# Attention's output product as three float32r products, with weights split early and streamed

**Profiler page.** One profiled execution on the slowest core, in us unless ns is written; L12 is line 12 of the kernel. 1 busy time (PEld: TensorE's weight loads), 2 busy tenths in 40 slices (PEclk: granted clock), 3 DMA queues, 4 the chain that ended last, 5 costly groups with the idle time before them and its releaser, 6 DMA issues. The chain is left out here.

```text
span 2721.0 us, 46479 instructions
## 1 busy us (share of the span) xinstructions
PE 2588.0 (95%) x16292; PEld 1692.4 (62%) x16293; DVE 1989.8 (73%) x3029; ACT 1553.2 (57%) x2634; POOL 855.9 (31%) x1053
## 2 busy tenths in 40 slices
PE   8999999999999989999999988999999699999988
PEld 6766888987999945655456655455555444444433
DVE  4976953676998279888877746675453789999968
ACT  2133888753677656888888857521010166666646
POOL 3422433222433301223443323111330133333346
PEclk9999999999999999999999999999999699999999
DMA  3311433231444432200210138744652498988867
GB/s 125 109 54 62 139 111 124 60 83 40 130 138 135 141 108 78 84 22 20 76 50 28 37 121 297 256 144 151 228 169 77 154 375 337 346 321 328 326 248 286
DMA packets 241758, 416.11 MB, mean 153 GB/s; under 512 B 31284, under 2 KB 156988, under 8 KB 232586
## 3 DMA queue, kind: packets, MB, share of 16 engines
q1 hardware_dynamic: 176978, 252.38, 27.7%
q0 software_dynamic: 26160, 85.89, 9.2%
q10 hardware_dynamic: 38416, 75.08, 7.5%
HBM read 319.93 MB, written 97.44 MB: 153 GB/s over the span
## 5 line engine op out<-in xcount | busy, mean ns | idle before, releaser
L557 PE MATMUL p_ps_acc<-p_x_hi,p_w_hi 128*128 128x352 f32 (+2 forms) x1480 | 526.9, 356 | 1.8 <-DVE p_x_lo L861 1.7
L557 PE MATMUL p_ps_acc<-p_x_lo,p_w_hi 128*128 128x352 f32 (+2 forms) x1480 | 518.0, 350 | 0.0
L557 PE MATMUL p_ps_acc<-p_x_hi,p_w_lo 128*128 128x352 f32 (+2 forms) x1480 | 517.8, 350 | 0.0
L902 DVE SCALAR_TENSOR_TENSOR g_shared<-g_late,p_taps,g_shared 128x1024 f32<-128x1024 f32 x360 | 435.1, 1236 | 8.5
L557 PEld LDWEIGHTS p_ps_acc<-p_x_hi,p_w_hi 128*128 128x128 f32 (+1 forms) x1480 | 275.9, 186 | 50.3 <-issue 21.3
L557 PEld LDWEIGHTS p_ps_acc<-p_x_lo,p_w_hi 128*128 128x128 f32 (+1 forms) x1480 | 276.1, 187 | 26.6 <-issue 0.5
L557 PEld LDWEIGHTS p_ps_acc<-p_x_hi,p_w_lo 128*128 128x128 f32 (+1 forms) x1480 | 275.6, 186 | 27.0
L3596 PE MATMUL e_ps_G<-l_wgu,e_xT 128*32 x656 | 290.7, 596 | 1.0 <-ACT e_xT L3657 1.0
L3596 PE MATMUL e_ps_G<-g_shared,e_xT 128*32 128x512 f32 x656 | 290.3, 595 | 0.0
L3596 PE MATMUL e_ps_G<-g_late,e_xT 128*32 128x512 f32 x1312 | 290.2, 595 | 0.0
L480 POOL CAST p_w_hi<-g_late 128x1024 fp32r<-128x1024 f32 x74 | 97.2, 1314 | 597.3 <-PE p_ps_acc L557 578.4
(11 more groups left out here) (644 smaller groups left out, 5587.2 us busy)
## 6 DMA issues: line engine op xcount, KB each, us to landing
g_late<-in_w_in_dram SPq DMA_DIRECT2D x72, 512.0 KB, 4.0
l_wgu<-in_w_gate_dram SPq DMA_DIRECT2D x32, 1024.0 KB, 12.0
l_wgu<-in_w_up_dram SPq DMA_DIRECT2D x32, 1024.0 KB, 14.8
l_wd<-in_w_down_dram SPq DMA_DIRECT2D x30, 1024.0 KB, 12.4
yb<-e_y ACTq DMA_DIRECT2D x41, 512.0 KB
featT<-p_stage ACTq DMA_DIRECT2D x28, 528.0 KB
featT<-p_stage ACTq DMA_DIRECT2D x28, 512.0 KB
g_late<-featT SPq DMA_DIRECT2D x54, 256.0 KB, 5.6
```

The costliest lines, as they stand in the source:

```text
L557: m = nc.tensor.matmul(bank(n, tb)[0:rows, 0:width], wp[:, slot, k, 0:rows], xp[:, k, at], start=(k == 0 and i == 0), stop=(k == KD - 1 an ...
L902: ch.mark(nc.vector.scalar_tensor_tensor(dst, src, wt, dst, ALU.mult, ALU.add))
```

**Old kernel.**

- time, median of 3 (lowest, highest): 2725.43 us (2722.24, 2725.68)
- span of the profiled execution: 2721.0 us
- TensorE matmul busy: 2588.0 us, 95%
- VectorE busy: 1989.8 us, 73%
- ScalarE busy: 1553.2 us, 57%
- GpSimd busy: 855.9 us, 31%
- attention's output product, first to last start: 1706.5 to 2034.8 us
- HBM, mean over the span: 153 GB/s

**Computes.**

```python
u, q, k, v, qi, ki, wi, g_conv, g_attn = project_inputs(x, w_in, b_in)
y_conv = conv_branch(u_hist, ...)
y_attn = jnp.einsum('bsa,ad->bsd', attend(q, k, v, qi, ki, wi), w_attn_out)   # 512 -> 1024
mix = jnp.einsum('bsd,de->bse', g_conv * y_conv + g_attn * y_attn, w_out)
x = layer_norm(DN_ALPHA * x + mix, ln1_g, ln1_b)
```

**Modification.** The product becomes hi x hi + hi x lo + lo x hi in float32r, accumulated in fp32. Weights and outputs are split in two parts each beforehand. The weights are split in the first stage (ScalarE rounds, GpSimd subtracts), stored to DRAM as eight pieces of 512 KB, and read again for every tile of mixing through a ring of three. The attention output of each token tile is split by GpSimd and stored as two parts, so the load of a block's outputs is 2 MB where it was 1 MB. The resident fp32 weights are gone from attention; for the sample group they are loaded in the last block. Buffers `wide`, `vnew` and `p_new` move.

```diff
@@ front: sync
+                    if n == 3:
+                        sp.wait_ge(turned, 16)
+                        for u in range(KD):
+                            src = c.inp["w_attn_out"][0][:, u * P:(u + 1) * P].rearrange("(k p) f -> p k f", p=P)
+                            sp.dma_start(branch_piece(u, 1), src).then_inc(wl_loaded, 16)
+                    if n == 8:
+                        sp.wait_ge(wl_split, KD)
+                        for u in range(KD):
+                            sp.dma_start(c.wa_split[u], arena[:, u * D:(u + 1) * D]).then_inc(wl_stored, 16)
@@ front: gpsimd
+                    if 3 <= n < 7:
+                        for u in (2 * (n - 3), 2 * (n - 3) + 1):
+                            pool.wait_ge(wl_hi_done, u + 1)
+                            raw = branch_piece(u, 1)
+                            nc.gpsimd.tensor_tensor(raw.bitcast(F32R), raw, branch_piece(u, 0), ALU.subtract).then_inc(wl_split, 1)
@@ front: scalar
+                def round_piece(u):
+                    if u == 0:
+                        act.wait_ge(wl_loaded, 16 * KD)
+                    nc.scalar.copy(branch_piece(u, 0).bitcast(F32R), branch_piece(u, 1)).then_inc(wl_hi_done, 1)
@@ attend_prompt: sync
-                    sp.wait_ge(t_kept, at.kept[at.turns["o", t]])
-                    for group in range(2):
-                        for x in range(2):
+                    sp.wait_ge(o_split, t + 1)
+                    for a in range(2):
+                        for group in range(2):
+                            for x in range(2):
...
@@ attend_prompt: scalar, keep_out
-                    if t >= 2:
-                        act.wait_ge(oT_stored[t % 2], 64 * (t // 2))
+                    if t:
+                        act.wait_ge(oT_stored[(t - 1) % 2], O_STORES * ((t + 1) // 2))
...
@@ attend_prompt: gpsimd
-                    elif unit < 4 + KEYS_EARLY + CB:
...
-                        pool.dma_start(wide_weights(c)[:, k], c.inp["w_attn_out"][0][k * P:(k + 1) * P, :]).then_inc(c.wa_loaded, 16)
+                def split_out(t):
+                    pool.wait_ge(t_kept, at.kept[at.turns["o", t]])
+                    nc.gpsimd.tensor_copy(oT_st[:, 0].bitcast(F32R), oT_st[:, 1]).then_inc(o_rounded, 1)
+                    pool.wait_ge(o_rounded, t + 1)
+                    nc.gpsimd.tensor_tensor(oT_st[:, 1].bitcast(F32R), oT_st[:, 1], oT_st[:, 0], ALU.subtract).then_inc(o_split, 1)
                 for g in range(NSLOT):
+                    if g % 4 == 2 and g > 4:
+                        split_out(g // 4 - 1)
@@ new helpers
+WA = 3
+def load_branch_weights(q, c, dst, i, loaded):
+    q.dma_start(dst.bitcast(F32).rearrange("p a k n -> p (a k n)"), c.wa_split[i % KD]).then_inc(loaded, 16)
+def load_outputs(q, c, first, b):
+    for a in range(2):
+        q.dma_start(first.oT[:, a].bitcast(F32), c.oT[a, :, b * 512:b * 512 + 512].rearrange("(k p) t -> p k t", p=P)).then_inc(first.o_loaded, 16)
@@ mix: sync
+                def wa_piece(i):
+                    if i < 8 * NB:
+                        if i >= WA:
+                            sp.wait_ge(ab_full, i - WA + 1)
+                        load_branch_weights(sp, c, wa_ring(i), i, first.wa_loaded[i % WA])
+                wa_piece(2)
                 for f in range(1, GS):
                     gate(0, f)
                 for b in range(NB):
                     for f in range(2, KD):
+                        wa_piece(8 * b + f + 1)
                         if f + GS - 2 < KD:
                             gate(b, f + GS - 2)
...
                         branch_input(b + 1)
+                        for i in (8 * b + 9, 8 * b + 10):
+                            wa_piece(i)
                         for f in range(GS):
                             gate(b + 1, f)
...
+                        if b == LAST_BLOCK and m < 2:
+                            sp.wait_ge(v_used, 60 + 4 * m)
+                            sp.dma_start(wa[:, 2 * m:2 * m + 2], ...).then_inc(branch_weights, 16)
@@ mix: tensor, branch
+                    pe.wait_ge(first.wa_loaded[i % WA], 16 * (i // WA + 1))
                     for k in range(CB):
-                        m = nc.tensor.matmul(pB[f % 2], wa[:, k, f * P:(f + 1) * P], oT[:, k, :], start=(k == 0), stop=(k == CB - 1))
+                        for a, x in ((0, 0), (0, 1), (1, 0)):
+                            m = nc.tensor.matmul(pB[f % 2], wa_ring(i)[:, a, k, :], oT[:, x, k, :], start=(k == 0 and a == x), stop=(k == CB - 1 and a == 1))
                     m.then_inc(ab_full, 1)
```

More of the change, by code:

```diff
@@ L326, in front @@
                                 "e_counted", "k_loaded"))
+        wl_loaded, wl_hi_done, wl_split, wl_stored = (ph.sem(n) for n in ("wl_loaded", "wl_hi_done", "wl_split", "wl_stored"))
         l_powers, l_begun, l_sided, l_mids, l_counted = (ph.sem(n) for n in ("l_powers", "l_begun", "l_sided", "l_mids", "l_counted"))
@@ L357, in row_of, with branch_piece @@
             return early_row(early, t) if t in EARLY_TILES else later_row(later, t)
+        def branch_piece(u, a):
+            return arena[:, u * D:(u + 1) * D].rearrange("p (a k n) -> p a k n", a=2, k=CB)[:, a]
         def until(e, n):
@@ L420, in _ @@
                         sp.wait_ge(turned, 16)
+                        sp.wait_ge(wl_stored, 16 * KD)
                         until(sp, INDEX_ENDS[0])
@@ L500, in _ @@
                         pool.wait_ge(turned, 16)
+                        pool.wait_ge(wl_stored, 16 * KD)
                         until(pool, INDEX_ENDS[0])
@@ L744, in early_relu @@
                     t, m, a, b = STEPS[i]
+                    if i == 0:
+                        act.wait_ge(wl_stored, 16 * KD)
                     act.wait_ge(e_full, 2 * i + 2)
@@ L837, in _ @@
                         evict(n, tb)
+                        if 1 <= n < 5:
+                            round_piece(2 * (n - 1) + tb)
                         for i in steps_at(n, tb, 1):
@@ L1442, in attend_prompt @@
         y_loaded, wc_loaded = ph.sem("y_loaded"), ph.sem("wc_loaded")
+        o_rounded, o_split = ph.sem("o_rounded"), ph.sem("o_split")
         v_loaded = [ph.sem(f"v_loaded{i}") for i in range(len(V_CUTS))]
@@ L1484, in _ @@
                             load_qi(j)
-                    sp.wait_ge(t_kept, at.kept[at.turns["o", t]])
-                    for group in range(2):
-                        for x in range(2):
-                            r0 = (4 * group + 2 * x) * HD
-                            sp.dma_start(c.oT[r0:r0 + P, rows_at(t)].rearrange("(r d) t -> d r t", d=HD),
-                                         oT_st[x * HD:(x + 1) * HD, t % 2, 2 * group:2 * group + 2, :]).then_inc(oT_stored[t % 2], 16)
+                    sp.wait_ge(o_split, t + 1)
+                    for a in range(2):
+                        for group in range(2):
+                            for x in range(2):
+                                r0 = (4 * group + 2 * x) * HD
+                                sp.dma_start(c.oT[a, r0:r0 + P, rows_at(t)].rearrange("(r d) t -> d r t", d=HD),
+                                             oT_st[x * HD:(x + 1) * HD, a, 2 * group:2 * group + 2, :]).then_inc(oT_stored[t % 2], 16)
                     if t == SAMPLES_AT:
@@ L1637, in keep_out @@
                     n = at.turns["o", t]
-                    if t >= 2:
-                        act.wait_ge(oT_stored[t % 2], 64 * (t // 2))
+                    if t:
+                        act.wait_ge(oT_stored[(t - 1) % 2], O_STORES * ((t + 1) // 2))
                     act.wait_ge(t_full, n + 1)
-                    nc.scalar.copy(oT_st[:, t % 2], ps_t[n % 3][:].rearrange("p (b q) -> p b q", q=P)).then_inc(t_kept, 1)
+                    nc.scalar.copy(oT_st[:, 1], ps_t[n % 3][:].rearrange("p (b q) -> p b q", q=P)).then_inc(t_kept, 1)
                 def exp(g, x):
@@ L1921, in gather @@
                         gather_keys(pool, c, key_slots(c)[u], u)
-                    elif unit < 4 + KEYS_EARLY + CB:
-                        k = unit - 4 - KEYS_EARLY
-                        if k == 0:
-                            pool.wait_ge(max_ready, 4 * max(TILES.index(10), TILES.index(11)) + 4)
-                        pool.dma_start(wide_weights(c)[:, k], c.inp["w_attn_out"][0][k * P:(k + 1) * P, :]).then_inc(c.wa_loaded, 16)
+                def split_out(t):
[3 more added lines that the diff above has]
+                    nc.gpsimd.tensor_tensor(oT_st[:, 1].bitcast(F32R), oT_st[:, 1], oT_st[:, 0], ALU.subtract).then_inc(o_split, 1)
                 for g in range(NSLOT):
+                    if g % 4 == 2 and g > 4:
+                        split_out(g // 4 - 1)
                     for i in range(-1, 6):
@@ L1942, in _ @@
                         gather(2 * (g - LAST_GATHERS) + 1)
+                split_out(NT - 1)
+O_STORES = 8 * 16
 KEYS_EARLY = 5
@@ L2036, in __init__ @@
     def __init__(self, ph):
-        self.sc = ph.sb("sc", [S, LS])
+        rows = ph.sb("sc", [2 * S, LS])
```

(47 more changed lines are left out.)

**Forecast.** TensorE's product was taken to bound much of mixing's tiles, with VectorE an equal limit in places and the DMA full in the first block; 12 us gained less 3 us in attention gave 9 us, so 2717 us, range 2703 to 2733.

**After the run.** The edit cost 1.7% of the run time.

| | before | after |
|---|---|---|
| time, median (lowest, highest) | 2725.55 us (2722.24, 2727.16) | 2771.14 us (2763.22, 2772.86) |
| ratio, 95% interval | | 1.0166 (1.0151 to 1.0181) |
| span of the profiled execution | 2721.0 us | 2761.5 us |
| first stage, last product of the input projection starts at | 960.6 us | 974.1 us |
| attention, from there to its last value product | 658.0 us | 658.7 us |

The kernel became 1.7% slower. The stages are cut at starts of TensorE's instructions in the timeline; they add up to the 40.5 us between the two spans: 13.5 + 0.7 + 4.0 + 15.6 + 9.7 - 2.9 = 40.6. The profiled execution of after is the quickest of its four (2763.22 us); the other three took 8 to 10 us more, at a mean granted clock of 0.968 to 0.970 (0.972 in the profiled one), and no profile here shows where.

A forecast was written before the change was run, and what follows sets the result against it.

The forecast's parts named there:

- A tile falls from 3.52 to 2.79 us on TensorE: Mixing: a weight tile of attention's output product takes 12 x 0.2325 = 2.79 us in float32r, was 3.52 us in fp32.
- 23 us of that are there to be had, 12 us reach the end: Mixing: 32 tiles would give 23 us; first block nothing, second 5 us, last two 3 to 4 us each.
- The streaming of the weights leaves the first block even, within 3 us, and the others their gains: Mixing: five pieces, 2.6 MB in 30 us, add 87 GB/s; first block gains between -2 and +3 us.
- a weight ring that stalls TensorE: Rival, mixing: full DMA costs first, third and fourth blocks about 4 us each, time 2735 us; slower overall given 0.20.
- The split of the weights lies in idle time of GpSimd: First stage: the splitting lies in idle time of GpSimd and ScalarE; no cost was counted for it.
- The split of the outputs costs 2 to 3 us in attention: Attention: GpSimd gets two passes a tile between steps of its threshold search, estimated at 2 to 3 us in all.

**Why the prediction was wrong.**

The prediction was 2717 us, 8 us faster; the kernel takes 2771.14 us, 45.6 us more than before. The main cause is that little of TensorE's saving was waited for (5.6 of 23 us came through in mixing's branch tiles, the tiles of this product), while the traffic and side work that paid for it held up the work behind them. With the streaming of the weights taken out the time fell to 2746.1 us; with GpSimd's subtraction of the weights out too, to 2735.9 us; with the second half of the outputs' load in blocks two to four out as well, to 2728.2 us, 1.0002 (0.9988 to 1.0015) of the time before. So the streaming costs 25.0 to 27.5 us, the subtraction 8 to 10 us, the doubled load of outputs 8 us by the medians and 12 us by the ratios of its two runs (1.0045 and 1.0002), and the float32r products, net of what is left of the change, give nothing. That last kernel is called the products alone from here on.

- **A tile falls from 3.52 to 2.79 us on TensorE.** This held: two tiles without a stop between them start 2.79 us apart (1750.09 and 1752.88 us, with the 2 MB of `w_out` and the first residual rows issued in another order).
- **23 us of that are there to be had, 12 us reach the end: none in the first of the four blocks, 5 us in the second, 3 to 4 us in each of the last two.** This step failed first. VectorE was allowed to become an equal limit in places, but its idle time was read from two tiles of the second block, 0.88 and 1.08 us each. In the first block VectorE had never waited for a product: it took 3.50 us for each tile, five steps of the sample group's search among them. With the products alone its tiles four to seven still start 3.50 us apart, TensorE waiting 0.44 to 0.49 us for VectorE, and in the third and fourth block TensorE waits 10.4 us for the sample group's gathered values (4.1 before). So even without streaming the blocks change by +0.8, -2.7, -0.6 and -3.1 us: they gain 152.9 - 147.3 = 5.6 us, and 4.8 us of that go at the end of attention.
- **The streaming of the weights leaves the first block even, within 3 us, and the others their gains.** This failed most in size. The DMA was full in the first block before the change (325 GB/s at a share of 1.03); there TensorE waited 13.15 us for five of the eight pieces, and the block took 42.3 us instead of 29.7. The second block, the one said to have room, took 41.3 us instead of 37.6, with 3.5 us of such waits; the third went from 40.1 to 40.7 us and the fourth from 45.5 to 44.2. The rival that the prediction named, a weight ring that stalls TensorE, was the right mechanism for the first block. It was priced at about 4 us lost in each of the first, third and fourth blocks; these changed by +12.6, +0.6 and -1.3 us, and the branch tiles lost 15.6 us in all.
- **What else shares the queue.** This was missing. The first residual rows are asked for behind the outputs, pieces and gates; VectorE's wait for them rose from 9.7 to 15.4 us in the first block and from 6.3 to 13.8 us in the third, and the output parts of mixing grew by 9.7 us. With the streaming out these two waits were 10.6 and 11.9 us, with the products alone 8.0 and 6.2 us: the first block's row is late mostly for the pieces, the third's mostly for the doubled outputs. Asking for the rows first, with the same bytes, brought these parts from 186.7 to 176.6 us (177.0 before the change), while the branch tiles stayed at 168.1 us (168.5): there order only moved the stop. The time of that run was 2754.6 us.
- **The split of the weights lies in idle time of GpSimd.** True of GpSimd, wrong for the time. VectorE was full with the convolution, and beside 17.5 us of GpSimd's subtraction it made 25 of the convolution's taps in 50 us instead of 30. TensorE then stood 8.45 us, with a granted clock of 0.83 over the 20 us around it; the stage ended 13.5 us later. Without the subtraction it ended 10.8 us earlier, with the loads, roundings and stores still in place. The other 2.7 us are not explained.
- **The split of the outputs costs 2 to 3 us in attention.** Attention itself grew by 0.7 us. But the last split and eight stores instead of four stand ahead of the next stage: up to the first branch tile 4.0 us more, and 4.8 us with the products alone. The timeline shows this order; no run takes the split out.

About VectorE and GpSimd, the Trainium skill, "SBUF — State Buffer", section "SBUF: two separate sides", states that the two share a pair of ports as an exclusive lock, also for a VectorE operation with two SBUF inputs against a GpSimd operation that reads SBUF. The trace agrees: the tap is such an operation, and its mean rose from 1643 to 2014 ns.

About the queue, the Trainium skill, "DMA: Bandwidth & Descriptors", section "Queues, rings and completion order", states that on each DMA engine the descriptors of a ring are consumed in order. The trace agrees: issued behind 2 MB of `w_out` at 1743.00 us, the first block's sixth piece let its tile start at 1755.22 us, and with `w_out` issued later that tile had no wait.

What stays open: three of the four executions took 8 to 10 us more than the profiled one, at a slightly lower mean granted clock (0.968 to 0.970 against 0.972). And with half the bytes of each streamed piece taken out it isn't settled how the loss in the branch tiles divides between bytes and order: 12.4 us came back by the medians, 4.2 us by the profile's branch tiles.

**What to carry to other kernels.**

Before a saving of one engine is counted, look at every stretch where it falls for an engine that never waits for it: such an engine sets the pace, whatever the first engine's busy share. A transfer that is to be streamed is priced by what already stands in its queue and by what will stand behind it. Idle time of GpSimd is not free while VectorE is full beside it.

**What the runs showed of the hardware.**

While GpSimd subtracted for 17.5 us of a 50 us stretch, VectorE's 128x1024 tap with two tensor inputs went from a mean of 1643 to 2014 ns; 25 taps at the old mean are 41 us, so about 9 us were lost, half of GpSimd's time. GpSimd is slowed too: a 128x512 subtraction took 2.21 us on average here and 1.26 us at the end of attention, where VectorE stood idle. Eight at 1.26 us are an estimated 10 us, about what VectorE lost. The slowing is tied to the overlap: in the kernel before, the 151 of 240 such taps that no rounding or subtraction of GpSimd overlapped took 1283 to 1287 ns each, and in the kernel after the 139 without overlap 1283 to 1289 ns.

In mixing the DMA moved 379 to 414 GB/s for seventeen microseconds on end, with its engines busy throughout. These are the tenths in which they were busy and the rate, per microsecond from 1724 to 1764 us after:

```profile
DMA  9999998799999999999999999999999999999999
GB/s 451 402 234 107 90 94 78 168 232 379 395 393 387 395 393 395 389 401 395 395 399 410 399 414 412 381 264 312 273 346 369 395 399 408 393 393 395 397 379 414
```

The seven microseconds near the start, at 78 to 234 GB/s, are nearly as busy as the rest (7 tenths or more). The change didn't bring this: the kernel before has the same dip at the start of mixing, down to 72 GB/s. Why less is moved there was not tried.
